# v, z and the second layer's memory projections as three matmul passes of high and low parts

### What is the reference?

```python
u, v, z, xbc, dt = jnp.split(h @ w_in, SPLIT0, axis=-1)
u = jax.nn.gelu(u)
v = layernorm(jax.nn.gelu(v), a_ln_g, a_ln_b)
ya = chunk_spatial_gate(u..., v..., a_ws, a_bs)
xbc, conv_new = causal_dwconv(xbc, conv0, conv_w, conv_b)
xbc = jax.nn.silu(xbc)
...
dtf = jax.nn.softplus(dt + dt_bias)
y, ssm_new = ssd_scan(xs4, dtf, a, bm, cm, ssm0)
yb = group_rmsnorm(y * jax.nn.silu(z), b_norm, B_GROUPS)
out = jnp.concatenate([ya, yb], axis=-1) @ w_out
...
mem_k_prompt = jnp.stack([mem_kv(mem_prompt, norm_mem[l], xa_wk[l]) for l in range(DEPTH)])
mem_v_prompt = jnp.stack([mem_kv(mem_prompt, norm_mem[l], xa_wv[l]) for l in range(DEPTH)])
```

### Which lines change?

v, z and kv4 to kv7 join the projections made of parts. ScalarE makes the high parts of h (8 copies) and of the second layer's memory (8 copies), VectorE the low parts, and both make the parts of 32 more quarters of weights (8 for v, 8 for z, 16 for kv4 to kv7) at the places that the diff shows: among the softplus steps, among the sample states and ahead of the tiles that they empty.

```diff
-SPLIT = {"out0", "xo0", "down", ...}
+SPLIT = {"v", "z", "kv4", "kv5", "kv6", "kv7", "out0", "xo0", "down", ...}
...
+            def project_kv_parts(g):
+                for k0 in range(0, DC, 2):
+                    q = at_quarter[0]
+                    at_quarter[0] += 1
+                    pe.wait_ge(lo_made, q + 1)
+                    _, hi, lo = quarter_of(q)
+                    for m in range(2):
+                        b = take(n_of(f"kv{g}", m)) if k0 == 0 else bank(n_of(f"kv{g}", m))
+                        for k in range(2):
...
+                            mm(b, x_hi[:, c, cols], hi[:, part], start=(c == 0), stop=False)
+                            mm(b, x_lo[:, c, cols], hi[:, part], start=False, stop=False)
+                            last = mm(b, x_hi[:, c, cols], lo[:, part], start=False, stop=(c == DC - 1))
...
-            project("v", HT, DC, D)
+            project_split("v", D, token_hi, token_lo, parts_of("v"))
-            project("z", HT, DC, D)
+            project_split("z", D, token_hi, token_lo)
-            project_kv(4, 0), project_kv(4, 1)
-            project_kv(5, 0), project_kv(5, 1)
+            project_kv_parts(4), project_kv_parts(5)
...                                            (kv6 and kv7 likewise)
 # ScalarE
+            for c in range(DC):
+                act.wait_ge(S("normed"), c + 1)
+                f(x_hi[:, c, :], HT[:, c, :], ACT.Copy).then_inc(S("x_hi_made"), 1)
             for c in range(CC):
                 b = tile(n_of("xbc", c))
...
+            first_hi("v")
             act.wait_ge(S("mem_turned"), 1)
             for l in range(2):
                 for c in range(DC):
                     last = f(MG[l][:, c, :], ps[...], ACT.Copy, scale=gain(MEM_G, l, c))
             last.then_inc(S("mem_by_act"), 1)
+            make_hi(range(hi_count[0], hi_count[0] + 2))
             act.wait_ge(S("dt_by_dve"), 1)
             f(dtr[3], dtr[3], ACT.Exp, scale=-1.0).then_inc(S("dt_by_act"), 1)
...
                 f(V[:, c, :], b[:, 0:T], ACT.Gelu_apprx_tanh).then_inc(empty["a"], 1)
+            first_hi("z")
             for c in range(CC):
                 act.wait_ge(S("conv_ready"), 1 + c // 4)
                 f(XBC[:, c, :], XBC[:, c, :], ACT.Silu, ...).then_inc(S("xbc_ready"), 1)
...
                 if c == 5:
+                    first_hi("kv4")
                     decay(5)
+            make_hi(range(hi_count[0], hi_count[0] + 2))
...
+            hi_ahead(n_of("kv7", 0), 0)
 # VectorE
+            first_lo("v")
             b = tile(n_of("dt"))
...
             TT(e_, e_, x_, ALU.max).then_inc(S("dt_by_dve"), 1)
+            make_lo([lo_count[0]])
             dve.wait_ge(S("dt_by_act"), 2)
...
             for k in range(7, 0, -1):
                 link(STT(out=p_, in0=p_, scalar=1.0 / (2 * k + 1), in1=z2_, ...))
+            make_lo([lo_count[0]])
...
+            lo_through("v", 7)
+            first_lo("z")
...
-            for b_ in range(6):
+            for b_ in range(5):
                 sample_state(b_)
-
+            first_lo("kv4")
+            sample_state(5)
+            make_lo(range(lo_count[0], lo_count[0] + 2))
             dve.wait_ge(S("v_root"), 1)
...
-            for b_ in range(6, NB):
-                sample_state(b_)
+            lo_through("wsT", 1, 3)
+            sample_state(6)
+            lo_through("kv6", 1, 3)
+            sample_state(7)
+            lo_through("kv7", 1)
```

More of the change, by code:

```diff
@@ L64 @@
 STEPS_MAX = 3 * NE
-SPLIT = {"out0", "xo0", "down", "out1", "xo1", "q0", "q1", "f", "q", "i", "g"} | {f"{kind}{i}" for kind in ("gate", "up") for i in range(6)}
+SPLIT = {"v", "z", "kv4", "kv5", "kv6", "kv7", "out0", "xo0", "down", "out1", "xo1", "q0", "q1", "f", "q", "i", "g"} | {f"{kind}{i}" for kind in ("gate", "up") for i in range(6)}
 SPLIT_NORMS = {2: "q0", 4: "gate0", 6: "f", 8: "q1"}
 PARTS, _made = {}, 0
-for _name, _n in (("out0", 2 * DC), ("q0", DC), ("xo0", DC), ("gate0", DC), ("down", FC), ("f", DC), ("out1", DC), ("q1", DC), ("xo1", DC)):
+for _name, _n in (("v", DC), ("kv", DC), ("out0", 2 * DC), ("q0", DC), ("xo0", DC), ("gate0", DC), ("down", FC), ("f", DC), ("out1", DC), ("q1", DC), ("xo1", DC)):
     PARTS[_name], _made = _made, _made + _n
@@ L864, in project_kv @@
                         last.then_inc(part_used, 1)
+            def project_kv_parts(g):
[7 more added lines that the diff above has]
+                        for k in range(2):
+                            c = k0 + k
+                            pe.wait_ge(S("x_lo_made"), PARTS["kv"] + c + 1)
+                            cols, part = slice(m * P, (m + 1) * P), slice(k * SL, (k + 1) * SL)
+                            mm(b, x_hi[:, c, cols], hi[:, part], start=(c == 0), stop=False)
+                            mm(b, x_lo[:, c, cols], hi[:, part], start=False, stop=False)
+                            last = mm(b, x_hi[:, c, cols], lo[:, part], start=False, stop=(c == DC - 1))
+                        if k0 + 2 == DC:
+                            last.then_inc(tile_done, 1)
+                        elif m:
+                            last.then_inc(part_used, 1)
+                    if k0 % KB == 2:
+                        at_block[0] += 1
             def transposes(n, items):
@@ L1058, in _ @@
             spread_bc(6)
-            project_kv(6, 0), project_kv(6, 1)
+            project_kv_parts(6)
             pe.wait_ge(S("v_normed"), DC)
@@ L1067, in _ @@
             spread_bc(7)
-            project_kv(7, 0), project_kv(7, 1)
+            project_kv_parts(7)
             for g in range(2):
@@ L1560, in decay @@
                 last.then_inc(S("s0_decayed"), 1)
+            for c in range(DC):
+                f(x_hi[:, c, 0:MEM], MG[1][:, c, :], ACT.Copy).then_inc(S("x_hi_made"), 1)
             act.wait_ge(S("exc_ready"), 1)
@@ L1843, in finish_norm, with part_lo @@
                                 in1=x_hi[:, c - 3, :].bitcast(F32), op0=ALU.mult, op1=ALU.subtract).then_inc(S("x_lo_made"), 1)
+            def part_lo(lo, whole, hi, name, c):
+                dve.wait_ge(S("x_hi_made"), PARTS[name] + c + 1)
+                return TT(lo, whole, hi.bitcast(F32), ALU.subtract)
             def times_rs(name, c, out):
@@ L1885, in _ @@
                 if c4 == 0:
+                    for c in range(DC):
+                        part_lo(x_lo[:, c, :], HT[:, c, :], x_hi[:, c, :], "v", c).then_inc(S("x_lo_made"), 1)
                     dve.wait_ge(S("mem_by_act"), 3)
@@ L2004, in sample_state @@
                 v.tensor_reduce(ysum[:, :, b_], t2, X, ALU.add).then_inc(S("s0_used"), 1)
-            for b_ in range(6):
+            for c in range(DC):
+                part_lo(x_lo[:, c, 0:MEM], MG[1][:, c, :], x_hi[:, c, 0:MEM], "kv", c).then_inc(S("x_lo_made"), 1)
+            for b_ in range(5):
                 sample_state(b_)
+            first_lo("kv4")
+            sample_state(5)
+            make_lo(range(lo_count[0], lo_count[0] + 2))
             dve.wait_ge(S("v_root"), 1)
@@ L2011, in _ @@
             for c in range(DC):
+                if c == 4:
+                    make_lo([lo_count[0]])
                 STT(out=V[:, c, :], in0=V[:, c, :], scalar=par[:, LNG + c:LNG + c + 1], in1=rs, op0=ALU.mult, op1=ALU.mult) \
@@ L2035, in _ @@
             link(TT(U[:, :, TP:T], U[:, :, TP:T], tmp, ALU.mult))
-            def part_lo(lo, whole, hi, name, c):
-                dve.wait_ge(S("x_hi_made"), PARTS[name] + c + 1)
-                return TT(lo, whole, hi.bitcast(F32), ALU.subtract)
             first_lo("out0")
```

### What did one profiled run look like?

The page is one execution under the profiler, slowest core; times in us unless marked ns, Lnnn a source line. Parts: engine busy times, 40 slices in busy tenths (PEclk is TensorE's granted clock), DMA queues, the critical chain, the costliest instruction groups (busy, mean ns, idle before and its releaser), DMA issues.

```text
span 2146.0 us, 30095 instructions
## 1 busy us (share of the span) xinstructions
PE 1987.5 (93%) x10773; PEld 1636.5 (76%) x10773; DVE 1485.3 (69%) x2172; ACT 1238.7 (58%) x1673; POOL 127.7 (6%) x163
## 2 busy tenths in 40 slices
PE   7989999888899987978777999999999999999996
PEld 5774647857899977977475888888888888888875
DVE  2404635473666366555546999999999999999997
ACT  3331434423544444444235888888888887888875
POOL 2000101010100000211100000000000000000110
PEclk9999999988999998979887999999999999999998
DMA  5324667364755524666618999999999999999992
GB/s 150 133 100 129 206 219 264 124 205 158 221 173 175 187 92 144 214 228 240 221 41 297 383 368 388 370 384 375 372 377 375 375 370 389 368 384 377 367 393 105
DMA packets 236095, 560.25 MB, mean 261 GB/s; under 512 B 10662, under 2 KB 13954, under 8 KB 236006
## 3 DMA queue, kind: packets, MB, share of 16 engines
q1 hardware_dynamic: 213422, 474.87, 61.6%
q0 software_dynamic: 22592, 84.26, 11.7%
HBM read 529.57 MB, written 29.62 MB: 261 GB/s over the span
## 4 chain that ended last, share of the span: by engine, by line
PE 83%; DVE 8%; DMA 4%; ACT 2%; issue 2%; POOL 1%; DVEq 0%; ACTq 0%; POOLq 0%
PE banks L1377 9%; PE banks L1379 9%; PE banks L1378 9%; PE banks L825 6%; PE banks L793 6%; PE banks L826 6%; PE banks L827 6%; PE banks L859 5%; PE banks L1370 5%; PE banks L1368 5%; PE banks L1369 5%; PE banks L879 2%; DMA arena<-in_state_hgrn 1%; PE banks L1387 1%; DVE weight_parts L1798 1%
## 5 line engine op out<-in xcount | busy, mean ns | idle before, releaser
L2414 DVE TENSOR_TENSOR weight_parts<-arena,weight_parts 128x1024 fp32r<-128x1024 f32 x672 | 805.4, 1231 | 63.4 <-ACT weight_parts L1747 32.7
L1747 ACT ACTIVATE weight_parts<-arena 128x1024 fp32r<-128x1024 f32 x672 | 701.0, 1061 | 145.7 <-PE banks L1379 91.9
L1377 PE MATMUL banks<-weight_parts,token_parts 128*128 128x512 f32 x896 | 356.2, 398 | 8.0 <-DVE weight_parts L2414 8.0
L1379 PE MATMUL banks<-weight_parts,token_parts 128*128 128x512 f32 x896 | 350.1, 391 | 0.0
L1378 PE MATMUL banks<-weight_parts,token_parts 128*128 128x512 f32 x896 | 349.5, 390 | 0.0
L825 PE MATMUL banks<-token_parts,weight_parts 128*128 128x264 f32 x992 | 299.6, 302 | 51.6 <-DVE token_parts L1842 22.7
L1426 ACT ACTIVATE weight_parts<-arena 128x1024 fp32r<-128x1024 f32 (+1 forms) x158 | 162.0, 1034 | 238.3 <-PE banks L827 171.4
L826 PE MATMUL banks<-token_parts,weight_parts 128*128 128x264 f32 x992 | 293.6, 296 | 0.0
L827 PE MATMUL banks<-token_parts,weight_parts 128*128 128x264 f32 x992 | 293.1, 296 | 0.0
L1798 DVE TENSOR_TENSOR weight_parts<-arena,weight_parts 128x1024 fp32r<-128x1024 f32 (+1 forms) x158 | 185.7, 1196 | 131.6 <-ACT weight_parts L1426 131.2
L825 PEld LDWEIGHTS banks<-token_parts,weight_parts 128*128 128x128 f32 x992 | 199.4, 201 | 58.4 <-issue 35.3
(11 more groups left out here) (451 smaller groups left out, 2354.1 us busy)
## 6 DMA issues: line engine op xcount, KB each, us to landing
arena<-in_moe_w_gate SPq DMA_DIRECT2D x112, 1024.0 KB, 7.6
arena<-in_moe_w_up SPq DMA_DIRECT2D x112, 1024.0 KB, 8.0
arena<-in_moe_w_down SPq DMA_DIRECT2D x112, 1024.0 KB, 7.3
arena<-in_ev_w_in SPq DMA_DIRECT2D x18, 1024.0 KB, 4.9
arena<-in_cache_mem_k POOLq DMA_DIRECT2D x16, 1024.0 KB, 6.1
arena<-in_cache_mem_v POOLq DMA_DIRECT2D x16, 1024.0 KB, 5.4
arena<-in_od_w_in SPq DMA_DIRECT2D x16, 1024.0 KB, 5.5
arena<-in_ffn_w_gate SPq DMA_DIRECT2D x10, 1024.0 KB, 5.0
```

What stands on the lines that cost most here:

```text
L1377: mm(out, xh, hi[:, cols], start=(c == 0), stop=False)
L1379: last = mm(out, xl, hi[:, cols], start=False, stop=(c == DC - 1))
L1747: f(wr_[:, q % QRING, 0, :], quarter(q), ACT.Copy).then_inc(S("hi_made"), 1)
L2414: TT(wr_[:, q % QRING, 1, :], quarter(q), wr_[:, q % QRING, 0, :].bitcast(F32), ALU.subtract) \
```

### What were the times without the change?

| | |
|---|---|
| median of 3 runs | 2150.61 us |
| profiled execution: time, span | 2147.68 us, 2146.0 us |
| PE busy | 1987.5 us, 93% |
| DVE busy | 1485.3 us, 69% |
| ACT busy | 1238.7 us, 58% |
| PE, DVE, ACT busy from 75 to 100 us | 21.92, 14.61, 10.11 us |
| PE, DVE, ACT busy from 100 to 125 us | 19.55, 0.47, 13.19 us |
| PE, DVE, ACT busy from 275 to 300 us | 24.29, 4.84, 4.12 us |
| PE, DVE, ACT busy from 300 to 325 us | 25.00, 12.26, 9.33 us |

### What happened to the run time?

The kernel now needs 0.59% more time.

| | median | runs | range |
|---|---|---|---|
| before | 2150.33 us | 20 | 2145.72 to 2154.87 us |
| after | 2164.72 us | 20 | 2152.83 to 2171.12 us |

The ratio is 1.0059, 95% interval 1.0047 to 1.0072: slower by 0.6%, or 12.7 us. The profiled execution after has a span of 2164.0 us, that of before 2146.0 us: 18.0 us apart, more than the medians. The 20 executions with the change lie in two groups, seven from 2152.83 to 2160.08 us and thirteen from 2163.92 to 2171.12 us, and the profiled one (2165.60 us) is of the longer group, so that places in single traces agree with the medians only to some microseconds.

What follows compares the result with a forecast made beforehand. TensorE was taken to bound both stretches, with feeding the trouble: late v (+6), z's parts (+2), shorter z (-6) and a few microseconds behind kv7 gave about +4 us, 2155 us, 8 in 10 between 2141 and 2167 us.

Steps and rivals of the forecast that it cites:

- Three passes are shorter by 0.09 us in a 264-column matmul: In v and z: a three-pass triple takes 0.36 us against 0.449 us in float32; fully fed, 128 x 0.09 = 11 us saved.
- The Exp ends near 93 us, the fourth low part near 101 us: Beside v: copies, two more high parts and Exp end near 93 us; low part four follows seven polynomial steps, near 101.
- v ends near 116 us instead of 110: In v: late low parts, and a fifth high part made only behind softplus, end v near 116 us instead of 110.
- z's first two high parts delay the silus by 2.1 us, and z ends about 3 us late: Between v and z: the parts (2.1 us) delay silus TensorE awaits; z, 6 us shorter itself, ends about 3 us late.
- kv4 to kv7 lose their 11 us again: In kv4 to kv7: waits for loads and low parts between sample states eat the 11 us that 64 x 0.17 would save.
- Behind the gate, whose input kv7 and the last sample state feed, everything only shifts: From the gate to the end: its input is a few microseconds late, and behind it everything only shifts, about +4 us.
- a late v (+6): In v: its end moves to near 116 us instead of 110.
- z's parts (+2): Ahead of z: its first two high parts, 2.1 us, delay the silus that TensorE awaits next.
- a shorter z (-6): In z: three-pass products make z itself 6 us shorter.
- a few microseconds behind kv7: Behind kv7: the gate's input, standing behind sample state 7, comes a few microseconds late.

### Why the prediction had the right side and too small a size

The main cause of the 0.6% is the order of the steps on ScalarE and VectorE beside v, and in it the place of the first gelu. With the change ScalarE waits for v's first load (81.7 us) before sixteen memory copies that used to run at 74.4 us; behind them come two more high parts, the Exp, softplus on VectorE (its end moved from 91.0 to 102.5 us), three more high parts and only then the first gelu, at 108.2 instead of 92.6 us. TensorE sums its products in four banks in turn, so v's fifth tile, the start of its second half, cannot begin before that gelu has emptied the first bank. Returning v alone to float32 gave a ratio of 1.0000 (0.9988 to 1.0011) against 1.0059 (1.0047 to 1.0072) with the change. Keeping all three-pass work and making the parts early and four gelus before the end of softplus gave 1.0003 (0.9987 to 1.0020), while making the parts early without moving the gelus gave 1.0059 (1.0040 to 1.0079), with TensorE idle for 10.4 us on the first gelu. Moving only the memory copies back ahead of v's load gave 1.0018 (1.0001 to 1.0035). So the loss is not the price of the three passes or of the added parts in themselves, but of where the parts and the gelus stand. How the microseconds add up is less firm: the two traces with and without the moved gelus differ by 6.3 us at the sums behind kv7, while the ratios differ by 0.0056, some 12 us.

Point by point:

- **Three passes are shorter by 0.09 us in a 264-column matmul.** Right for the rate at the full clock. z, whose parts were in time, took 25.0 us instead of 28.7, 3.7 us of the nearly 6 that 64 x 0.09 gives; the granted clock was 0.80 and 0.78 in the eight microseconds around its start, after TensorE's wait for the silus, and some 16 of its 192 products started 0.22 us apart instead of 0.12, which is about 1.6 us of what is missing. The Trainium skill, in "FP8 and Floating Point Precision", section "TensorE Precision Notes", counts four passes for true float32; the trace is near it, with 0.449 us for 264 columns, 3.7 times the 0.12 us of one fp32r pass.
- **The Exp ends near 93 us, the fourth low part near 101 us.** Right: 93.2 us, and 99.75 + 1.24 = 101.0 us.
- **v ends near 116 us instead of 110.** This is the term that was mis-sized, at 6 us where the trace has 13.4: the last v gelu started at 123.3 instead of 109.9 us. The prediction let the second half start as soon as the fifth part was made, near 105 us; it started at 108.7 us, behind the first gelu, which stood behind the fifth, sixth and seventh high parts, a wait for v's fourth block (its load starts at 101.0 us, when the fourth low part has freed the slot) and a table load. And the prediction gave every quarter the full rate. Some 53 of v's 192 products started 0.22 us apart instead of 0.12, which is about 5.3 us more: first after the wait for v's load, again after 6.06 us idle, again after 3.09 us. The sum: 192 x 0.12 = 23 us of products, 9.4 us idle and 5.3 us of lower clock make 38 of the 39.2 us from v's first product to its last gelu, against 28.8 us before. The Trainium skill, in "TensorE: Matmul & The Clock Gate", section "What's actually happening", says that an idle array runs at 1.2 GHz and a busy one at 2.4; the trace of v agrees, with 0.50 behind each wait and 1.00 later.
- **z's first two high parts delay the silus by 2.1 us, and z ends about 3 us late.** Wrong with the change: ScalarE made them while it waited for TensorE, at 114.5 and 117.5 us, before v's last gelus. With v in float32 they did stand there, for 1.99 us. z itself was to be 6 us shorter and was 3.7, and it ended 10.2 us late.
- **kv4 to kv7 lose their 11 us again.** Right. The chain that ended last goes in that stretch, after the change, from load to part to load:

```profile
290.77 2.37 DVE weight_parts L1832 x2
...
293.16 4.86 DMA arena<-in_xa_wk
...
298.05 1.06 ACT weight_parts L1448
299.11 0.98 ACT arena L1471 x2
...
300.11 3.75 DMA out_mem_k<-arena
...
303.88 1.07 ACT weight_parts L1448
...
306.22 5.15 DMA arena<-in_xa_wv
...
321.24 5.41 DMA arena<-in_xa_wv
```

  A block's load starts when a low part has freed its slot; the low parts stand between sample states; and one load also waits on the queue behind the store of a finished projection. From z's end to the sums behind kv7 it took 181.6 us with the change and 179.6 us before. In five other kernels with the same kv program it took 177.1 to 185.4 us. With kv4 to kv7 alone in float32 the ratio was 1.0040 (1.0025 to 1.0054): by that they would have a third of the loss, but the interval overlaps that of the change, and whether they cost anything is not settled.
- **Behind the gate, whose input kv7 and the last sample state feed, everything only shifts.** Not in the traces: the profiled execution with the change lost another 5.7 us from the sums behind kv7 to the end. But kernels that share this part of the program also differ in it: with v in float32 it took 1818.2 us, with the parts early and four gelus ahead of the end of softplus 1813.8 us, and before the change 1813.3 us. The 32 mixing matmuls right behind the sums took 14.8 us in the first (336.6 to 351.4) and 9.3 us in the second (337.6 to 346.9), with a granted clock of 0.67 and 1.00 from 336 to 362 us. So a part of such differences is the clock; what sets the clock there was not tried, and whether the change itself costs anything there is open.

The forecast of +4 us was the sum of a late v (+6), z's parts (+2), a shorter z (-6) and a few microseconds behind kv7. In the two profiled executions the terms were +13.4 up to the transposes, -3.2 to z's end, +2.0 to the sums that follow kv7 and +5.7 to the end; by the medians the whole was +12.7. The side was right, at a chance of 0.45, for the reason given (parts behind the memory copies and the softplus steps). The step that failed in size is v's: the prediction followed the weights' parts to TensorE, and not the bank that the product goes to, and it priced v's products at the full clock behind the waits.

### What carries over to other kernels?

When a projection is fed by parts that two other engines make, follow two chains to the matmul: the one that brings its operands and the one that empties its bank. In programs of fixed order a wait moved up (here a first high part that waits for a load, ahead of copies that were ready) delays everything behind it on that engine, and reaches TensorE through whatever stands last: put first what another engine waits for, and what waits for a load last. Here that one move, the memory copies back ahead of v's first high part, took the ratio from 1.0059 to 1.0018. And price a wait on TensorE higher than its length, with the rate behind it taken from rows after a wait, not from a steady stretch.

### What did the runs show of the hardware that was not expected?

- The lower clock behind a wait cost some four tenths of the wait itself: in v some 38 products started 0.10 us late behind the waits of 6.06 and 3.09 us, 3.8 us beside 9.15 us of idle time. (The other 1.5 us of v's 5.3 stand behind the wait for its load.)
- The same mixing matmuls took 9.3 us at a granted clock of 1.00 and 14.8 us in a trace where it was 0.67, with the same program in that stretch. The clock did not fall behind a wait there: with v in float32 TensorE counts as busy throughout, from before 336 to 352 us, and the clock went from 1.00 (336 to 338 us) to 0.50 (340 to 352 us) all the same, while TensorE ran matmuls with one-row operands in turn with the 128 x 128 ones:

```profile
336.00:338.00 2.00, 2.00 (x12) 1.22 (x12) 1.70 (x6) 0.46 (x1) 0.53 (x1) 1.00 0.35 103
344.00:346.00 2.00, 2.00 (x6) 1.13 (x5) 0.85 (x2) 0.42 (x1) 0.00 (x0) 0.50 0.00 0
```

- A switch of ScalarE's table cost 1.28 us and no more: a high part ended at 106.90 us, the table load ran from 106.91, and the gelu started at 108.20 us. The kernel with the gelus split by the two small activations makes two more of these switches than the one it was derived from (five against three in this stretch), and its ratio to the kernel before was still 1.0003.
